# Keys and queries of the prompts from scaled rows, with the shift added as a product of its own

**Trace summary.** How to read it: one execution, slowest core, us unless ns; L and a number is a source line. 1 busy time by engine, 2 the same in 40 slices (tenths; PEclk the granted TensorE clock), 3 DMA queues, 4 the chain that set the end, 5 groups by cost and what they waited for, 6 DMA issues and landing times.

```text
span 427.5 us, 7599 instructions; the slowest of 8 cores (422.5 to 427.5 us)
## 1 busy us (share of the span) xinstructions
PE 344.2 (81%) x2665; PEld 188.3 (44%) x2698; DVE 206.4 (48%) x356; ACT 197.8 (46%) x370; POOL 111.6 (26%) x155
## 2 busy tenths in 40 slices
PE   0113694869999898787799499897999999999995
PEld 0113261426555554434344245565555556444442
DVE  1112221642235655736605676888477777323322
ACT  4420121851558756656663565756255555232111
POOL 8000130200243642312311203675333333200000
PEclk9999996969999999899889689999899999999999
DMA  7999999997799999999800892099999000011121
GB/s 163 190 174 175 170 317 166 179 243 217 116 184 185 169 159 158 167 172 171 152 2 2 125 215 54 2 154 161 171 173 179 2 2 0 2 49 49 51 76 73
DMA packets 15205, 55.25 MB, mean 129 GB/s; under 512 B 1824, under 2 KB 3264, under 8 KB 12736
## 3 DMA queue, kind: packets, MB, share of 16 engines
q0 software_dynamic: 9360, 43.11, 59.5%
q1 hardware_dynamic: 5808, 11.65, 9.1%
HBM read 88.94 MB, written 5.78 MB: 222 GB/s over the span
## 4 chain that ended last, share of the span: by engine, by line
PE 64%; DMA 11%; DVE 7%; issue 7%; ACT 6%; POOL 2%; another core or an unknown queue 1%; ACTq 0%; DVEq 0%; POOLq 0%
PE pp L535 14%; PE pp L715 13%; PE pp L740 12%; DMA wka<-w_a 10%; PE pp L727 8%; PE pp L712 4%; PE pp L788 2%; PE pp L698 2%; DMA HB<-nabias 2%; PE pp L670 2%; PE pp L654 1%; ACT yjunk L897 1%; PE pp L527 1%; PE pp L584 1%
## 5 line engine op out<-in xcount | busy, mean ns | idle before, releaser
L715 PE MATMUL pp<-h2T,wu 128*128 128x512 bf16 x260 | 64.5, 386 | 3.3 <-DVE ta L1131 2.7
L931 ACT ACTIVATE ta<-pp,cst_s 128x772 f32<-128x772 f32 x34 | 33.8, 993 | 46.9 <-PE pp L727 44.9
L974 ACT ACTIVATE PT<-pp 128x516 bf16<-128x516 f32 (+5 forms) x52 | 41.0, 810 | 24.3 <-PE pp L654 13.6
L740 PE MATMUL pp<-wd,aTb 128*128 128x512 bf16 x199 | 45.9, 379 | 1.2 <-POOL aTb L1407 0.9
L727 PE MATMUL pp<-h2T,wu 128*128 128x260 bf16 (+1 forms) x352 | 44.7, 273 | 1.6 <-DVE taO L1131 1.6
L1407 POOL TENSOR_TENSOR aTb<-ta,ta 128x772 bf16<-128x772 f32 x17 | 31.0, 1823 | 56.1 <-DVE ta L1131 49.3
L1128 DVE SCALAR_TENSOR_TENSOR ta<-pp,cst_s,ta 128x771 f32<-128x771 f32 x34 | 34.7, 1019 | 21.6 <-ACT ta L931 21.6
L727 PEld LDWEIGHTS pp<-h2T,wu 128*128 128x128 bf16 x352 | 34.1, 97 | 14.0 <-issue 2.3
L715 PEld LDWEIGHTS pp<-h2T,wu 128*128 128x128 bf16 x272 | 26.8, 99 | 29.2 <-issue 4.8
L1131 DVE SCALAR_TENSOR_TENSOR ta<-pp,cst_s,ta 128x771 f32<-128x771 f32 x34 | 34.7, 1021 | 3.5
L527 PE MATMUL pp<-identb,xn 128*128 128x128 bf16 x96 | 9.3, 255 | 30.4 <-DVE xn L1066 29.7
(11 more groups left out here) (209 smaller groups left out, 599.5 us busy)
## 6 DMA issues: line engine op xcount, KB each, us to landing
wm<-w_mod POOLq DMA_DIRECT2D x12, 1024.0 KB, 16.9
wu<-w_up POOLq DMA_DIRECT2D x22, 512.0 KB, 16.3
wd<-w_down POOLq DMA_DIRECT2D x11, 512.0 KB, 21.6
HB<-nabias POOLq DMA_DIRECT2D x4, 580.5 KB, 9.5
xP<-xp SPq DMA_DIRECT2D x4, 512.0 KB, 12.0
xws<-xw POOLq DMA_DIRECT2D x4, 512.0 KB, 53.4
wo<-w_out POOLq DMA_DIRECT2D x1, 2048.0 KB, 32.1
Gbc<-gsc SPq DMA_DIRECT2D x2, 1024.0 KB, 17.0
```

The source lines that it names most:

```text
L715: pe.e.matmul(ps[b], lhsT=w[:, kc, gv, :], rhs=h2T[:, kc, 0:512], start=(kc == 0), stop=(kc == 7))
L740: ins = pe.e.matmul(ps[BANKS[st][0]], lhsT=aT(g)[:, c0:c0 + 128], rhs=wd[:, g, hf * 512:(hf + 1) * 512], start=(g == 0), stop=(g == NPAIR ...
L931: act.e.activation(out=t_, in_=pu, func=AF.Identity, bias=cbT[:, ch:ch + 1], scale=cwT[:, ch, 1:2]).then_inc(act_ffn.h, act_ffn.tick(("mid ...
L974: act.e.activation(out=PT[u % 4][:, :, 0:width], in_=src, func=AF.Exp).then_inc(act_attn.h, act_attn.tick(("exp", u)))
```

**Starting point.**

| what | us |
|---|---|
| time, median of 2 runs | 430.1 (428.75 to 431.44) |
| the profiled execution's own time | 428.57 |
| span of its slowest core (the others 422.5 to 427.4) | 427.5 |
| TensorE busy | 344.2 |
| VectorE, ScalarE, GpSimd busy | 206.4, 197.8, 111.6 |
| 55.25 MB in DMA packets, share of the 16 engines' span | GpSimd's queue 59.5%, SyncE's 9.1% |

**Computes.**

```python
def adaln(cond, w_mod, b_mod):
    m = (jax.nn.silu(cond) @ w_mod + b_mod)[:, None, :]
    return jnp.split(m, 6, axis=-1)          # shift1, scale1, gate1, shift2, scale2, gate2

h = rmsnorm(x, g_mix_pre) * (1 + sc1) + sh1
qa, ka, va, qb, kb, vb = jnp.split(h @ w_in, ...)   # 512, 512, 512, 512, 128, 128 columns
...
# prompts: full attention in each prompt; ka, va, kb, vb are outputs too
# sample: neighbourhood attention (qa, ka, va + cache, a bias) and window attention (qb, kb, vb + cache)
x = x + gt1 * rmsnorm(concat(rmsnorm(oa), rmsnorm(ob)) @ w_out)
x = x + gt2 * rmsnorm(conv_ffn(modulate(rmsnorm(x), sh2, sc2)))
```

**Modification.** The prompts' rows are multiplied by the scale alone (`mA`, into `hA`), and keys, values of the window heads and queries are projected from those. The shift, laid out over 128 rows (`bB`, `Bbc`), is multiplied with the same weights (`bK`, `bV`), and the products `BK`, `BV`, `bQ` are added afterwards: to the keys by VectorE (`kA`), to the window heads' keys and values by GpSimd (in `kv`), to the queries in their eviction (`qe`). The large value projection `V` still reads fully modulated rows (`mod.0`, now after the first sample keys). GpSimd's queue has the prompt's rows first, and the two shift blocks of `w_mod` behind the sample's rows. The stores of new keys and values are issued by GpSimd (`sk`, `skv`, `sv`) and no longer by SyncE. The list of steps and the choice of evicting engine are new in many places.

```diff
+ns.0 ns.1 tp.0 ns.2 tp.1 ns.3 tp.2 cm.2 tp.3 cm.3 ld.mod.4 ld.mod.5 mA.0 K.0 K.1 K.2 K.3 kv.0 kv.1 kv.2 kv.3 qa.0 qa.1 qa.2 qa.3 nq.4 nq.5 nl.4 nl.5
+nx.4 nx.5 tp.4 nq.6 nq.7 tp.5 nl.6 nl.7 nx.6 nx.7 tp.6 nq.8 nq.9 tp.7 nl.8 nl.9 nx.8 nx.9 tp.8 cm.0 tp.9 rope.0 cm.1 mod.1 bB.0 kaW.0.0 bV.0 kaW.0.1
+qe.0 bK.0 qe.1 kaW.1.0 qe.2 qe.3 mod.0 kaW.1.1 kA.0 kA.1 kaW.2.0 kA.2 kA.3 skv.0 skv.1 skv.2 skv.3 sk.0 sk.1 sk.2 sk.3 kaW.2.1 V.0 KT.0 V.1 KT.1 V.2
+KT.2 V.3 KT.3 sv.0 sv.1 sv.2 sv.3 kaW.3.0 kaW.3.1 qaO.0 qaO.1 qaO.2 qaO.3 qk.0 qk.1 ld.swm ld.mod.8 vaW.0 vaW.1 gt.4 qk.2 pv.0 fin.0 gt.5 fin.1 qk.3
...
+        def shift_keys():
+            pe.wait_ge(dve_norm, "Bbc")
+            ins = contract(ps[BANKS[("bK", 0)][0]][:, 0:512], lambda kc: Bbc[:, kc, :], lambda kc: w_s["ka"][:, kc, :])
+            ins.then_inc(pe_cm.h, pe_cm.tick("bK"))
+
+        def shift_values():
+            pb = ps[BANKS[("bV", 0)][0]]
+            pe.wait_ge(dve_norm, "Bbc")
+            contract(pb[:, 0:256], lambda kc: Bbc[:, kc, :], lambda kc: w_s["kv"][:, kc, :])
+            for c in range(4):
+                ins = contract(pb[:, 256 + c:257 + c], lambda kc: w_s["qa"][:, kc, c * 128:(c + 1) * 128], lambda kc: Bbc[:, kc, 0:1])
+            ins.then_inc(pe_cm.h, pe_cm.tick("bV"))
...
+            elif k == "mA":
+                dve.wait_ge(dve_norm, "AB0")
...
+                for kc in range(8):
+                    dve.e.tensor_scalar_mul(out=hA[:, kc, :], in0=hT_P[:, kc, :],
+                                            scalar1=AB[:, 0, 0, 2 * kc:2 * kc + 1]).then_inc(dve_norm.h, dve_norm.tick(("hA", kc)))
...
+            elif k == "kA":
...
+                dve.e.tensor_tensor(out=row, in0=row, in1=BK[:], op=ALU.add).then_inc(dve_norm.h, dve_norm.tick(("kA", st[1])))
...
-        for jc in (2, 3, 0, 1):
-            load_mod(jc)
+        for t in range(4):
+            pool.e.dma_start(out=xP[:, t, :], in_=di["xp"].ap()[t * 128:(t + 1) * 128, :]).then_inc(l_xp[t].h, l_xp[t].tick("in", 16))
+        load_mod(2)
+        load_mod(3)
         load_w("ka", di["w_a"].ap()[0])
         load_w("kv", di["w_kv"].ap())
         load_w("qa", di["w_a"].ap()[1])
         for t in range(6):
             pool.e.dma_start(out=xO[:, t - 2, :] if t in (2, 3) else xws[t if t < 2 else t - 2][:],
                              in_=di["xw"].ap()[t * 128:(t + 1) * 128, :]).then_inc(l_xw[t].h, l_xw[t].tick("in", 16))
+        load_mod(0)
+        load_mod(1)
         load_w("va", di["w_a"].ap()[2])
         load_w("qb", di["w_qb"].ap())
...
+                if k == "kv":
+                    pool.wait_ge(dve_norm, "BV")
+                    pool.e.tensor_tensor(out=src, in0=src, in1=BV[:], op=ALU.add).then_inc(pool_cast.h, pool_cast.tick(("kvA", t)))
...
+            elif k == "sk":
+                t = st[1]
+                pool.wait_ge(dve_norm, ("kA", t))
+                pool.e.dma_start(out=do["nak"].ap()[t * 128:(t + 1) * 128, :], in_=stg_k[:, t, :]).then_inc(s_k.h, s_k.tick("all", 16))
...
         sp.e.dma_start(out=cst[:], in_=di["cst"].ap()).then_inc(l_cst.h, l_cst.tick("all", 16))
-        for t in range(4):
-            load_x(xP[:, t, :], di["xp"].ap()[t * 128:(t + 1) * 128, :], l_xp[t])
+        sp.wait_ge(l_w["kv"], "all")
```

More of the change, by code:

```diff
@@ L136 @@
 ORDER = """
[L137 to L144, removed]
@@ L145 @@
-pv.25 qk.27 qk.28 pv.26 t2.1 pv.27 qk.29 ld.up.7 wo.2.0 pv.28 fin.18 qk.30 ld.up.6 wo.2.1 qk.31 pv.29 yg.2.0 yg.2.1 ys.2 qk.32 pv.30 wo.3.0 yy.2 qk.33
-fin.19 pv.31 pv.32 ld.up.8 ld.up.9 yg.3.0 ld.hb.2 qk.34 gn.4 wo.3.1 nl.12 qk.35 pv.33 ys.3 nx.12 yg.3.1 pv.34 qk.36 yy.3 qk.37 pv.35 t2.2 qk.38 pv.36
-fin.20 ld.hb.3 nl.13 cm.6 qk.39 pv.37 nx.13 qk.40 pv.38 t2.3 qk.41 pv.39 m2P qk.42 pv.40 qk.43 pv.41 fin.21 qk.44 pv.42 qk.45 pv.43 qk.46 pv.44 qk.47
+ns.0 ns.1 tp.0 ns.2 tp.1 ns.3 tp.2 cm.2 tp.3 cm.3 ld.mod.4 ld.mod.5 mA.0 K.0 K.1 K.2 K.3 kv.0 kv.1 kv.2 kv.3 qa.0 qa.1 qa.2 qa.3 nq.4 nq.5 nl.4 nl.5
@@ new lines @@
+nx.4 nx.5 tp.4 nq.6 nq.7 tp.5 nl.6 nl.7 nx.6 nx.7 tp.6 nq.8 nq.9 tp.7 nl.8 nl.9 nx.8 nx.9 tp.8 cm.0 tp.9 rope.0 cm.1 mod.1 bB.0 kaW.0.0 bV.0 kaW.0.1
+qe.0 bK.0 qe.1 kaW.1.0 qe.2 qe.3 mod.0 kaW.1.1 kA.0 kA.1 kaW.2.0 kA.2 kA.3 skv.0 skv.1 skv.2 skv.3 sk.0 sk.1 sk.2 sk.3 kaW.2.1 V.0 KT.0 V.1 KT.1 V.2
+KT.2 V.3 KT.3 sv.0 sv.1 sv.2 sv.3 kaW.3.0 kaW.3.1 qaO.0 qaO.1 qaO.2 qaO.3 qk.0 qk.1 ld.swm ld.mod.8 vaW.0 vaW.1 gt.4 qk.2 pv.0 fin.0 gt.5 fin.1 qk.3
+qk.4 fin.2 pv.1 pv.2 qb.0 pv.3 qb.1 fin.3 vaW.2 ld.mod.9 ld.wo kbW.0 qk.5 pv.4 qk.6 fin.4 kbW.1 qb.2 gn.0 qk.7 qk.8 fin.5 pv.5 qbO.0 qb.3 fin.6 pv.6
@@ new lines @@
+pv.7 qk.9 qk.10 cm.8 fin.7 ld.mod.10 qbO.1 qk.11 fin.8 vaW.3 fin.9 pv.8 gn.1 pv.9 vaW.4 ld.mod.7 cm.9 qk.12 fin.10 pv.10 qbO.2 vaW.5 fin.11 pv.11
+qk.13 qbO.3 pv.12 qk.14 gn.2 vx gt.10 ld.mod.6 fin.12 pv.13 fin.13 vbW pv.14 qk.15 qk.16 qk.17 ld.up.0 cm.7 pv.15 fin.14 fin.15 ld.mod.11 ld.up.1
+ld.hb.0 qk.18 wo.0.0 yg.0.0 pv.16 ld.hb.1 wo.0.1 qk.19 qk.20 pv.17 yg.0.1 yy.0 ys.0 pv.18 qk.21 pv.19 gn.3 wo.1.0 ld.up.3 qk.22 pv.20 nl.10 fin.16
+wo.1.1 pv.21 yg.1.0 yg.1.1 ys.1 ld.up.2 yy.1 ld.up.4 qk.23 nx.10 qk.24 pv.22 fin.17 qk.25 pv.23 qk.26 nx.11 nl.11 t2.0 pv.24 gt.11 pv.25 qk.27 qk.28
@@ L148 @@
+pv.26 t2.1 pv.27 qk.29 wo.2.0 fin.18 qk.30 ld.up.6 ld.up.5 wo.2.1 qk.31 pv.28 pv.29 yg.2.0 yg.2.1 ys.2 qk.32 pv.30 wo.3.0 yy.2 qk.33 fin.19 pv.31
+pv.32 ld.up.7 ld.up.8 ld.up.9 yg.3.0 ld.hb.2 qk.34 gn.4 wo.3.1 nl.12 qk.35 pv.33 ys.3 nx.12 yg.3.1 pv.34 qk.36 yy.3 qk.37 pv.35 t2.2 ld.hb.3 qk.38
+pv.36 fin.20 nl.13 cm.6 qk.39 pv.37 nx.13 qk.40 pv.38 qk.41 t2.3 pv.39 m2P qk.42 pv.40 qk.43 pv.41 fin.21 qk.44 pv.42 qk.45 pv.43 qk.46 pv.44 qk.47
 pv.45 qk.48 pv.46 fin.22 qk.49 qk.50 pv.47 pv.48 qk.51 pv.49 pv.50 pv.51 fin.23 uP.0 um.0 gn.5 woA.4.0 woA.4.1 woA.5.0 woA.5.1 ut.0 wo.4.0 wo.4.1
-yg.4.0 ys.4 wh wo.5.0 yg.4.1 wo.5.1 yy.4 nq.14 h1 yg.5.0 nl.14 ys.5 nx.14 uP.1 yg.5.1 um.1 h2 t2.4 yy.5 nq.15 t2.6 ut.1 uP.2 nl.15 nx.15 um.2 uP.3 m2H
@@ L150 @@
-um.3 ut.2 uP.4 um.4 t2.5 ut.3 uP.5 uP.6 um.5 ut.4 um.6 ut.5 ut.6 um.7 uP.7 uP.8 ut.7 um.8 uP.9 um.9 ut.8 ut.9
+yg.4.0 ys.4 wh wo.5.0 yg.4.1 h1 wo.5.1 yy.4 nq.14 yg.5.0 nl.14 ys.5 nx.14 uP.1 yg.5.1 um.1 h2 t2.4 yy.5 nq.15 t2.6 ut.1 uP.2 nl.15 m2H nx.15 um.2 uP.3
+um.3 ut.2 uP.4 um.4 t2.5 ut.3 uP.5 uP.6 um.5 ut.4 um.6 ut.5 uP.7 ut.6 um.7 uP.8 ut.7 um.8 uP.9 ut.8 ut.9 um.9
 """
@@ L186, in bank_table @@
         k = st[0]
-        if k in ("ns", "nq", "nl", "nx", "ys", "yg", "yy", "si", "mod", "m2P", "m2H", "fin", "h1", "h2", "um", "ut", "ld"):
+        if k in ("ns", "nq", "nl", "nx", "ys", "yg", "yy", "si", "mod", "m2P", "m2H", "mA", "bB", "kA", "qe", "sk", "sv", "skv", "rope", "fin", "h1", "h2", "um", "ut", "ld"):
             continue
@@ L193, in bank_table @@
             b = (st[1] % 2,)
-        elif k in ("tp", "KT"):
+        elif k in ("bK", "bV"):
+            b = (0 if k == "bK" else 1,)
+        elif k in ("tp", "KT") or k == "kaW" and sn == 0:
             b = (2 + tn % 2,)
             tn += 1
-        elif k in ("K", "kv", "qa", "V") or k in ("kaW", "qaO") and sn == 0:
+        elif k in ("K", "kv", "qa", "V") or k == "qaO" and sn == 0:
             b = (4 + pn % 4,)
@@ L239 @@
 EV_ACT = set(step(x) for x in """
-K.0 K.1 KT.0 KT.3 V.0 V.2 kaW.0.0 kaW.0.1 kaW.2.1 kv.2 kv.3 qa.0 qa.1 qa.2 qaO.0 qaO.1 qaO.2 qaO.3 qb.0 qb.1 qb.3 t2.2 tp.0 tp.1 tp.3 tp.4 tp.5 tp.6
-tp.8 vaW.3 vbW
+K.0 K.1 K.2 V.2 V.3 kaW.0.0 kaW.0.1 kaW.1.0 kaW.2.1 kv.1 qa.0 qa.1 qa.2 qa.3 qaO.1 qaO.2 qaO.3 qb.0 qb.1 qb.2 qe.1 qe.3 t2.0 t2.2 tp.2 tp.3 tp.4 tp.6
+vaW.1 vaW.3 vaW.4 vx
 """.split())
 def evict_table():
-    kinds = ("K", "kv", "qa", "KT", "V", "qb", "tp", "qaO", "kaW", "vbW", "vx", "vaW", "t2")
+    kinds = ("K", "kv", "qe", "KT", "V", "qb", "tp", "qaO", "kaW", "vbW", "vx", "vaW", "t2")
     return {st: "act" if st in EV_ACT else "dve" for st in SCHED if st[0] in kinds and not (st[0] == "t2" and st[1] >= 4)}
@@ L356, in emit @@
     rt_hi = a.pos
+    sq_lo = a.pos
     sq = a.take("sq", [128, 4, NO], BF16, 64)
@@ L373, in emit @@
     stg_k = k_.take("stg_k", [128, 4, 512], F32)
+    ha_ = Arena(nc, v_lo, wm_lo)
+    hA = ha_.take("hA", [128, 8, 512], BF16)
+    sh_ = Arena(nc, y_lo, y_lo + 4096)
+    Bbc = sh_.take("Bbc", [128, 8, 128], BF16)
+    BK = sh_.take("BK", [128, 512], F32)
+    shv_ = Arena(nc, sq_lo, v_lo)
+    BV = shv_.take("BV", [128, 256], F32)
+    bQ = shv_.take("bQ", [128, 4], F32)
     v_ = Arena(nc, v_lo, wm_lo)
@@ L483, in bank_free @@
                     pe.wait_ge(dve_norm, p)
+                elif k == "bK":
+                    pe.wait_ge(act_norm, "BK")
+                elif k == "bV":
+                    pe.wait_ge(dve_norm, "BV")
                 elif k in ("qbO", "kbW"):
@@ L514, in bank_free @@
                             pe.wait_ge(sem_, ("h2", p[1], h2_last(p[1], eng)))
+                elif k == "qa":
+                    pe.wait_ge(act_ev if EV[("qe", p[1])] == "act" else dve_ev, ("qe", p[1]))
                 elif EV[p] == "act":
@@ L545, in project @@
```

(101 more changed lines are left out.)

**Forecast.** Loads one behind another bound the kernel until about 90 us, nearly full DMA engines from 100 to 211 us. Of 11 us gained, about 5 are given back: 430.1 - 6 = 424 us, 8 times in 10 between 417 and 431 us.

**After the run.** The kernel now needs 0.55% more time.

The kernel before takes 430.32 us (median of 41 runs), the changed kernel 432.67 us (median of 42). The ratio of the changed kernel to the one before is 1.0055, with a 95% interval of 1.0042 to 1.0069: slower by about half a per cent, by 2.4 us. The times are medians of all runs, but the ratios and their intervals leave out executions in which the cores of a die ran at a lower granted clock, and for the last two experiments that left only two runs of the kernel before, 428.70 and 428.88 us, hence their wide intervals. Each ratio is taken against runs on the same chip.

The account below looks back on a forecast made before the run.

Parts of the forecast that it names:

- The early part: Up to the first prompt scores: moving shift blocks back starts projections some 10 us, the attention about 11 us sooner.
- The bound: From 100 to 211 us: DMA engines nearly full, so about 5 of the 11 us are given back.
- the sum for the bias blocks of the neighbourhood attention: At the last bias blocks: loads sooner only by the free 4.8 us and a little, 6 us off the total.
- The rival in the prediction: GpSimd's queue: sixteen stores delay casts and the attention's first loads, nothing left or a little lost, 434 us; no separate chance.

Follow-up runs that it names:

- the last two experiments: The changed kernel with block 9 of `w_mod` and output weights requested after `gt.5`, 428.5 us; then also `w_up` blocks 5 to 8 earlier, 426.51 us.

**Why the prediction was wrong.**

The measured 432.67 us lie above the stated range of 417 to 431 us and above the 430.32 us of the kernel before, where 424 us had been forecast.

**The early part held.** The prediction had the prompts' projections starting near 36 us, the sample's keys near 69 and the first scores at 99 to 100. The trace of the changed kernel has 33.0, 70.2 and 98.9 us. The products with the shift, 4.8 us of TensorE's time together, were carried within that.

**The bound was named rightly, but where it bites first was missed.** The prediction said that the DMA engines are nearly full from 100 to 211 us and would not let the whole lead pass, and saw this at the bias blocks near 211 us. The first load of this stretch to be waited for is another one, some 65 us earlier: block 10 of `w_mod`, which is multiplied with the conditioning vector for the gate of the feed-forward part. TensorE waits for it 6.2 us on the slowest core, 2.6 to 7.4 us on the eight. Its product comes at 146.1 us (median core) against 148.4 in the kernel before: of a lead of 10.4 us at the first scores, 2.3 are left. The wait is 5.2 us of that loss (median core). About 3 us more go to products that the new list puts ahead of this one, and that part is lost without these waits too: with the loads of two other blocks left out of both kernels the lead fell from 10.2 to 7.2 us over the same stretch. The Trainium skill, "TensorE: Matmul & The Clock Gate", in its part "Packing small matmuls — row/col tiling", says that matmuls run strictly in their order; this trace agrees: the attention products listed behind that product start only at 147.98 us, though ScalarE had written what they read by 140.5 us.

**The step that failed is the sum for the bias blocks of the neighbourhood attention, "they can come sooner only by the free 4.8 us and a little", taken as a gain of 6 us.** It took for granted that the load requests would move forward with TensorE. In the new list they do so by little or not at all. Block 8 was asked for only 3.9 us sooner, and block 9 and the output weights at 114.3 and 114.8 us, 3 to 4 us later than in the kernel before, though the first scores came 12 us sooner on that core; the sixth to eighth blocks of `w_up` moved back by 5 to 9 us as well. So the free time of the DMA engines was hardly used: a share of 0.80 in 100 to 120 us, against 0.76 before, and 0.93 in 160 to 200 us where it had been 1.03. The third bias block, which that sum had coming 6 us sooner, was used at 211.7 us, in the kernel before at 211.0: a gain of nothing. From there to the end all kernels of this study need the same 214 to 215 us. The prediction had the list with the places of all these requests in the diff and did not read it.

**The main cause of the measured outcome is the stream of loads behind 100 us: it is asked for too late for the earlier start, and TensorE waits for it. That is shown.** With 4 MB of it left out (blocks 8 and 9 of `w_mod`) the changed kernel took 425.2 us and the kernel before 430.2, unchanged: 5.1 us of the lead then reached the end. With the full loads, but block 9 and the output weights asked for at 108 us and four blocks of `w_up` asked for earlier, the changed computation took 426.5 us, 0.9946 of the kernel before (0.9901 to 0.9990), where it had been 1.0055. That is a gain of some 2.3 us by the ratio, where 6 had been forecast: with its loads asked for earlier the change comes out ahead, but by less than half of the forecast.

**The rival in the prediction was wrong in kind.** It was that the stores in GpSimd's queue and the additions would delay the casts and the first loads of the attention, 434 us. The time came near it, but not by that way: the first scores were not late, and leaving out loads alone gave 7 us back. GpSimd had issued the last of the sixteen stores by 98.2 us and then stood idle for 5.5 us, waiting for TensorE, before it asked for block 8; in 104 to 106 us the DMA engines' share was 0.24, so the stores' bytes did not stand in the way either. The Trainium skill, "DMA: Bandwidth & Descriptors", section "Issuing engines are not separate DMA queues", says that transfers share the same 16 engines whoever starts them. This case agrees: with the stores and the loads of the prompts' rows moved from one to the other, GpSimd's queue went from 59.5 to 62.8% and SyncE's from 9.1 to 5.1%, at 55.25 and 55.26 MB and a mean of 129 GB/s in both.

**What stays open.** How the gain splits between the two sets of moved requests: asking for block 9 and the output weights early gave, alone, 0.9994 with an interval of 0.9937 to 1.0051, which touches the changed kernel's; moving the requests of `w_up` on top of it took off another 2.0 us, and 3 us where it was tried with the output weights ahead of block 8. The cost of the added work by itself was not measured, nor that of the products that the new list puts ahead of the one with block 10; in the kernels with the two loads left out about half of the lead of 10.2 us was lost even so. Two moves were not tried: the waiting product further back in TensorE's list, so that the attention behind it could go on, and the product that frees block 8's buffer ahead of the first scores again.

**What to carry to other kernels.**

Before counting a gain of an earlier start, list the next loads in the order of their landing, with the time of each request and the free time of the DMA engines up to it: the first load that lands later than the new time of its use gives the cap, and it may be a small one for a side product, as it was here. When a change renews the order of the steps, compare the places of the load requests first; a request that stays behind turns the gained time into a wait. Asking earlier is no gain in itself either: with the 4 MB of the output weights put in front of a 2 MB block that was needed sooner, the kernel took 435.6 instead of 432.7 us.

**What the runs showed of the hardware.**

TensorE's wait for block 10 of `w_mod` cost more than its length. After the 6.17 us without work ahead of the product at 147.0 us the granted clock was 0.50, that is 1.2 of 2.4 GHz, in the next 2.5 us; 32 matmuls of one shape took 1.04 us there, and 0.63 us at 131.81. The rows are of the changed kernel, the slowest core:

```profile
140.00:147.00 7.00, 0.83 (x11) 0.46 (x10) 1.67 (x4) 2.26 (x6) 0.98 (x2) 0.81 0.99 167
147.00:149.50 2.50, 2.50 (x46) 1.85 (x47) 0.92 (x3) 0.30 (x1) 0.69 (x2) 0.50 1.06 174
```

A mean DMA share near 1 does not by itself say that a load is late. In the kernel before the share from 120 to 150 us was 1.00 as well, and TensorE of its slowest core waited for no load there:

```profile
120.00:150.00 30.00, 27.73 (x325) 15.93 (x327) 15.28 (x45) 21.49 (x40) 15.33 (x24) 1.00 1.00 181
```
